# A two-layer streaming encoder on eight cores: the next group's first steps moved from layer 1's norm stage to the seam between the layers

## The chip, the cores and the metric

One Trainium2 chip, all 8 cores. Each core runs the same program on its own data: two new streams of 2048 frames and one running stream of 16 frames. Nothing is exchanged between cores. The metric is the device time of the slowest core in microseconds (us).

## The reference

`x` is (16, 2048, 1024) for the new streams and (8, 16, 1024) for the running ones. Two layers, then a last RMSNorm:

```
layer 0: z = rmsnorm(x) @ w_in0                   # 1024 -> 7 x 512: q, k, v, g_a, u_b, v_b, g_b
  s  = q.k/8 + T5 bias, chunk-causal mask, two maps per head, 4 heads
  o  = rmsnorm((softmax(s1) - lam*softmax(s2)) @ v) * 0.8 * silu(g_a)
  zv = layernorm(gelu(v_b)) ; out_b = gelu(u_b) * (causal_128x128(zv) + b_s) * silu(g_b)
  x  = x + concat(o, out_b) @ w_out0              # k, v are results too
layer 1: a, b, g = split(rmsnorm(x) @ w_in1)      # 1024 -> 3 x 1024
  c  = depthwise causal conv of width 31 of a*sigmoid(b)
  x  = x + (silu(layernorm(c)) * silu(g)) @ w_out1
y = rmsnorm(x)
```

## The kernel before, in words

The two streams of a core are cut into tiles of 128 frames, two tiles are a group, and a stream has eight groups; sixteen groups run one after the other, and then the running stream as a group of one tile. Attention of tile t looks at t + 1 tiles of keys, so groups grow over a stream and start small again with the second. `w_in0` and `w_out0` stay in SBUF; `w_in1` (eight blocks `w1c`, two buffers) and `w_out1` (four blocks `wo1c`, two buffers) are loaded anew in every group by SP.

Order is what the host program writes: `S.add(engine, fn, reads, writes)` appends an instruction (or a run of matmuls) to its engine's list, and waits are derived from the keys it reads and writes. Each engine works through its list in that order, DMAs of SP too. So where a part is emitted decides what it stands behind, on five queues at once.

A tile's layer 0 is a set of parts (`l0_parts`). `A0`: `norm_a` (ACT squares and sums, L389; POOL two small steps, L378 and L379; DVE scales into a bf16 scratch, L391). `A0b`: `norm_b` (PE eight transposes into the one bank pT, L400; DVE evacuates, L403). `A1`: K, V and Q projections (L449, eight matmuls each), copies by ACT and DVE (L467, L468, L474, L475, L481), stores of K and V by SP, transposes of q and k (L486) and their copies (L489, L490). `H`: eight steps (4 heads, 2 maps), each `QK` of the next (L575, L577, exp by ACT L580), one part of `G`, and `PV` (L595), with `POST` (L602 to L607) after each second. `G` is the spatial-gating branch: `G0`, `G3` are gates (projection, tanh L418, product L419); `G1`/`G1b` and `G2`/`G2b` are gelus (projection; ACT L423, L424; POOL L425, L426; ACT tanh L430; DVE L431); `G2c`, `G2d` the layernorm (L513 to L528), `G4`, `G4b` the spatial product (L545) and its closing (L552, L553). `FIN` (L612 to L614) closes attention, and `O0` makes the output product (transposes L620, copy L623, products L630, residual L633). `G0` is emitted ahead of the first `QK`, the other nine parts one to a step and the last after `FIN`; a first tile's `O0` stands in the second tile's second step, followed by layer 1's norm of that first tile.

Layer 1 (`l1_group`): the norms of both tiles (for the second after its `O0`), and then for each of eight channel blocks the projections (L721), POOL building the convolution's diagonals (L726), DVE and ACT gating (L731 to L739), the convolution as 124 small matmuls (L748), evacuation (L754, L755) and statistics (L759, L760). Behind it the norm stage: `stats` (L805 to L809), `norm` in two halves of four blocks (DVE L817, POOL L820, ACT L823 and L824, DVE L827, POOL L830), and `tail` (loads of `wo1c`, products L842, residual L847, last norm L851 to L856, store of y from buffer T[4:6]).

Around the change the main loop of before does this: the two `A0` of the next group are emitted inside the convolution loop (`early_hook` at the third block), the two `A0b` after `stats`, one `A1` after each half of `norm`, and then `tail`. The second tile's `O0` (`pending_O`) is emitted after layer 1's `norm_b` of the first tile. The next group's `emit_rest` begins with `G0`. Scratch of `A0` is `xs` for a first tile and `qkb` for a second.

Of the kernel before, what the change touches and what calls it, by code (L numbers as in the profile page):

```python
# [146 lines left out]
def build_program(n_prompt_tiles=NTILE, do_sample=True, nseq=2):  # L147
# [285 lines left out]
    def l0_parts(xslot, ti, sample, seq, par):  # L433
# [18 lines left out]
            return pb, pk  # L452

        if par == 0:
            a_scr, a_keys, a_sidx = xs[:, :], ["xsL", "xsH"], 0
        else:
            a_scr, a_keys, a_sidx = qkb[:, :], ["qb", "kb"], 3

        def A0():
            norm_a(xin, xk, a_scr, a_keys, a_sidx)  # L460
# [176 lines left out]
        for n, (h, c) in enumerate(hcs):  # L637
            pre = (lambda n=n: QK(*hcs[n + 1])) if n + 1 < 8 else None
            post = (lambda h=h: POST(h)) if c == 1 else None
            Hs["steps"].append((pre, (lambda h=h, c=c: PV(h, c)), post))  # L640
        return {"A": [A0, A0b, A1], "G": [G0, G1, G2, G1b, G2b, G2c, G2d, G3, G4, G4b], "H": Hs, "O": [O0]}

    def emit_A(parts):
        for p in parts:
            for f in p["A"]:
                f()

    def emit_rest(parts, after_first_O=None):
        pending = None
        for p in parts:  # L650
            Hs, G = p["H"], list(p["G"])
            G.pop(0)()
            Hs["first"]()
            for n, (pre, pv, post) in enumerate(Hs["steps"]):
                if pre is not None:
                    pre()
                if n == 1 and pending is not None:
                    pending()
                    pending = None
                    if after_first_O is not None:  # L660
                        after_first_O()
                        after_first_O = None
                if G:
                    G.pop(0)()
                pv()
                if post is not None:
                    post()
            Hs["fin"]()
            while G:
                G.pop(0)()  # L670
            if pending is not None:
                pending()
            pending = p["O"][0]
        return pending
# [2 lines left out]
        for c in range(2):  # L677
            dma("sp", w1c[:, c % 2, :], w1s_d.ap()[c], r=[("w1s", c)], w=[("w1c", c % 2)])

    def l1_group(xslots, nt, sample, seq, tile0, first, last, pending_O=None, w_prefetched=False, norm_a_done=(), early_hook=None):  # L680
        Tn = 128 * nt
        if KL1 <= 0:
            return
# [2 lines left out]
        if first and not sample:  # L686
            S.add("pool", lambda e: e.memset(uT[:, :, 0:30], 0.0), r=[("uT", c) for c in range(8)], w=[("uTh", c) for c in range(8)])
        elif sample:
            stv = T[0:30, 0:2, :].rearrange("p a b -> p (a b)")
            dma("sp", stv, sc_d.ap(), r=[("T", 0), ("T", 1)], w=[("T", 0), ("T", 1)])  # L690
            for c in range(8):
                S.add("pe", lambda e, c=c: e.transpose(pM[:, 0:30], stv[:, c * 128:(c + 1) * 128], idf[0:30, 0:30]), r=[("T", 0), ("T", 1), "idf"], w=["pM"])
                S.add("dve", lambda e, c=c: e.tensor_scalar(uT[:, c, 0:30], pM[:, 0:30], 2.0, None, ALU.mult), r=["pM", ("uT", c)], w=[("uTh", c)])
            dma("sp", c1s_d.ap()[0:14, :], sc_d.ap()[16:30, :])
        else:
            for c in range(8):
                S.add("pool", lambda e, c=c: e.tensor_copy(uT[:, c, 0:30], uT[:, c, 256:286]), r=[("uT", c)], w=[("uTh", c)])
        for k, xslot in enumerate(xslots):
            if k == len(xslots) - 1 and pending_O is not None:
                pending_O()  # L700
            if k not in norm_a_done:
                l1_norm_a(xslot, k)
            scr, sk = l1_scr(k)
# [107 lines left out]
        def p2_norm(c0):  # L811
            if True:
                cs = list(range(c0, c0 + 4))
                sets = {c: (T[:, 2 + (c % 4), 0:Tn], T[:, 2 + (c % 4), 256:256 + Tn], ("T", 2 + (c % 4))) for c in cs}
                for c in cs:
                    t1, t2, k1 = sets[c]
                    S.add("dve", lambda e, c=c, t1=t1: e.tensor_tensor(t1, yb[:, c, 0:Tn], M_, ALU.subtract), r=[("yb", c), ("PT", 0)], w=[k1])  # L817
# [52 lines left out]
    groups = []  # L870
# [19 lines left out]
        return [l0_parts(sl[k], t0 + k, False, seq, k) for k in range(2)]  # L890

    parts = None
    if groups:
        load_group(0)
        parts = make_parts(0)
        emit_A(parts)
    for gi in range(len(groups)):
# [1 line left out]
            load_group(gi + 1)  # L899
        prefetch_w1()  # L900
        sl_ = slots_of(gi)
        pend = emit_rest(parts, after_first_O=lambda: l1_norm_a(sl_[0], 0))
        seq, t0 = groups[gi]
        nxt_parts = make_parts(gi + 1) if gi + 1 < len(groups) else None

        def early():
            if nxt_parts is not None:
                nxt_parts[0]["A"][0]()
                nxt_parts[1]["A"][0]()
        p2 = l1_group(sl_, 2, False, seq, t0, first=(t0 == 0), last=(t0 + 2 >= n_prompt_tiles), pending_O=pend, w_prefetched=True, norm_a_done=(0,), early_hook=early)  # L910
        if p2 is None:
            if nxt_parts is not None:
                early()
        nxt = None
        if nxt_parts is not None:
            parts = nxt_parts
            nxt = [parts[0]["A"][1], parts[1]["A"][1], parts[0]["A"][2], parts[1]["A"][2]]
        if p2 is None:
            if nxt:
                for f in nxt:  # L920
                    f()
            continue
        p2["stats"]()
        if nxt:
            nxt[0]()
            nxt[1]()
        p2["norm"][0]()
        if nxt:
            nxt[2]()
        p2["norm"][1]()  # L930
        if nxt:
            nxt[3]()
        p2["tail"]()
    if do_sample:
        for j in range(16):
            dma("pool", VA[:, j, :, 0:128], cv_d.ap()[j * 128:(j + 1) * 128, :].rearrange("p (h d) -> p h d", h=4), w=[("VA", j)])
# [12 lines left out]
        parts = [l0_parts(sl, 16, True, 0, 0)]  # L949
        emit_A(parts)  # L950
        pend = emit_rest(parts)
        p2 = l1_group([sl], 1, True, 0, 0, first=True, last=True, pending_O=pend)
        if p2 is not None:
            p2["stats"]()
            p2["norm"][0]()
# [91 lines left out]
```

How the kernel before makes its waits and increments, by code:

```python
        def run(ename, eng):  # L124
            waited = {}
            for op in self.ops[ename]:
                for d in sorted(op.deps, key=lambda d: d.val):
                    k = id(d.sem)
                    if waited.get(k, 0) < d.val:
                        eng.wait_ge(d.sem, d.val)
                        waited[k] = d.val
                if op.fn is None:
                    continue
                ins = op.fn(eng)
                if op.dma:
                    ins.then_inc(op.sem, 16)
                elif op.needed:
                    ins.then_inc(op.sem, 1)
```

## Time and profile before

| | us |
|---|---|
| median of 2 runs | 4041.04 (4040.51 to 4041.57) |
| the profiled execution | 4046.89 |
| its span on the slowest core (core 1) | 4045.2 |
| spans of the eight cores | 4005.7 to 4045.2 |
| busy on core 1: PE, DVE, ACT, POOL | 2556.8, 1167.3, 1099.9, 1052.7 |
| granted TensorE clock, mean | 0.787 |

PE is TensorE's matmuls, PEld its weight loads, DVE VectorE, ACT ScalarE, POOL GpSimd, SPq the queue on which SP issues DMAs. A row of a timeline gives the start in us, the duration in us, engine, line, operation, output<-inputs, shapes and how many instructions it merges; in brackets is the idle time of the engine ahead of it and what ended that. A row of a group of instructions gives after the bar the busy time in us and the mean of one in ns, and then the idle time in us ahead of them. All rows are of core 1.

### The profile page before, as it was taken

What the parts mean: (1) busy time and instruction counts of PE and PEld (TensorE: products, weight loads), DVE (VectorE), ACT (ScalarE), POOL (GpSimd) and SP (SyncE); (2) the same over time, 40 slices, a digit from 0 to 9 for tenths busy, and PEclk for the clock granted to TensorE, in tenths of its full rate; (3) what the DMA queues carried; (4) which work ended last, traced back from release to release, by engine and by line L of the source; (5) the groups of instructions that cost most, each with busy time, mean ns of one, the idle gap of its engine ahead of it and who ended that gap; (6) DMA issues with size and microseconds to landing.
All of it is one profiled execution on the core that took longest, in us unless ns stands there. A gap on an engine that the chain in (4) does not pass through costs nothing.

```text
span 4045.2 us, 78472 instructions; the slowest of 8 cores (4005.7 to 4045.2 us)
## 1 busy us (share of the span) xinstructions
PE 2556.8 (63%) x30272; PEld 1695.7 (42%) x30272; DVE 1167.3 (29%) x2328; ACT 1099.9 (27%) x2457; POOL 1052.7 (26%) x1344
## 2 busy tenths in 40 slices
PE   0056666666676677766657576767776676777163
PEld 0025353444444455544434353535453544555133
DVE  0032423233332323132232323232323233222221
ACT  0021313232322324142212222231414233241131
POOL 1122322222222322222222323222222222222321
PEclk9978777787878786877868687878787886878567
DMA  9911112121201021110211111121212120211402
GB/s 132 157 50 49 68 48 68 48 69 38 79 25 61 32 69 48 49 68 32 66 44 57 45 62 46 54 63 48 68 48 69 40 76 1 69 37 49 70 24 71
DMA packets 109728, 232.41 MB, mean 57 GB/s; under 512 B 46525, under 2 KB 64605, under 8 KB 109361
## 3 DMA queue, kind: packets, MB, share of 16 engines
q1 hardware_dynamic: 60129, 205.37, 15.5%
q0 software_dynamic: 49232, 22.02, 4.8%
q8 instruction: 245, 4.01, 0.4%
q14 instruction: 122, 1.00, 0.1%
HBM read 206.18 MB, written 43.26 MB: 62 GB/s over the span
## 4 chain that ended last, share of the span: by engine, by line
PE 41%; issue 14%; DVE 13%; ACT 13%; DMA 9%; POOL 7%; SPq 1%; DVEq 1%; ACTq 1%; POOLq 0%
PE pB L748 7%; PE pS L748 6%; PE pA L721 4%; PE pS L721 4%; DMA wo1c<-wo1s_scr 3%; PE pA L449 3%; ACT PT L580 2%; PE pA L630 2%; PE pA L842 2%; PE pB L449 2%; ACT T L823 2%; PE pO L595 2%; PE pB L630 2%; POOL stt L379 2%; PE pB L721 2%
## 5 line engine op out<-in xcount | busy, mean ns | idle before, releaser
L726 POOL TENSOR_TENSOR dgc<-blk,wdwT 128x992 bf16<-128x992 f32 x136 | 265.6, 1962 | 397.2 <-PE pB L748 205.3
L449 PE MATMUL pA<-w,xnT 128*128 128x512 bf16 x792 | 290.8, 533 | 35.4 <-DVE T L552 15.9
L748 PE MATMUL pB<-uT,dgc 32*32 32x256 bf16 (+1 forms) x8432 | 274.6, 290 | 56.9 <-DVE PT L739 55.1
L595 PE MATMUL pO<-VA,PT 128*128 128x130 bf16 x2312 | 242.0, 270 | 88.5 <-ACT PT L580 88.3
L575 PE MATMUL pS<-qT,KT 64*128 64x128 bf16 x1562 | 208.0, 257 | 118.1 <-ACT PT L580 115.3
L748 PEld LDWEIGHTS pB<-uT,dgc 32*32 32x32 bf16 x8432 | 230.6, 100 | 97.1 <-issue 71.5
L449 PE MATMUL pB<-w,xnT 128*128 128x512 bf16 x792 | 259.1, 486 | 8.2 <-DVE stt L602 8.2
L748 PE MATMUL pS<-uT,dgc 32*32 32x256 bf16 (+1 forms) x8432 | 241.9, 268 | 33.7 <-DVE PT L739 32.4
L595 PEld LDWEIGHTS pO<-VA,PT 128*128 128x128 bf16 x2312 | 204.2, 124 | 135.1 <-issue 125.0
L378 POOL TENSOR_SCALAR stt<-stt 128x1 f32<-128x1 f32 (+1 forms) x132 | 25.4, 192 | 887.5 <-ACT xs L389 339.9
L580 ACT ACTIVATE PT<-pS 128x512 bf16<-128x512 f32 (+3 forms) x454 | 241.7, 535 | 45.2 <-PE pS L575 15.2
L748 PEld LDWEIGHTS pS<-uT,dgc 32*32 32x32 bf16 x8432 | 209.4, 92 | 62.5 <-issue 48.3
L721 PE MATMUL pS<-PT,w1c 128*128 128x256 bf16 (+1 forms) x1632 | 186.2, 272 | 42.6 <-ACT ysq L755 38.8
L721 PE MATMUL pA<-PT,w1c 128*128 128x256 bf16 (+1 forms) x1088 | 153.5, 304 | 70.8 <-ACT ysq L755 44.3
L575 PEld LDWEIGHTS pS<-qT,KT 64*128 64x128 bf16 x1562 | 121.5, 110 | 183.0 <-issue 162.1
L721 PEld LDWEIGHTS pS<-PT,w1c 128*128 128x128 bf16 x1632 | 154.4, 99 | 71.6 <-issue 55.1
L842 PE MATMUL pA<-wo1c,yb 128*128 128x256 bf16 x528 | 93.1, 350 | 129.2 <-DMA wo1c<-wo1s_scr 58.4
L449 PEld LDWEIGHTS pA<-w,xnT 128*128 128x128 bf16 x792 | 97.5, 128 | 170.1 <-issue 145.4
L607 ACT ACTIVATE junk<-T 128x128 bf16<-128x128 f32 x132 | 41.1, 311 | 452.7 <-DVE T L606 452.7
L575 PE MATMUL pM<-qT,KT 64*128 64x128 bf16 x750 | 111.6, 258 | 78.1 <-ACT PT L580 77.2
L732 DVE SCALAR_TENSOR_TENSOR uT<-T,pS 128x256 bf16<-128x256 f32 (+1 forms) x68 | 28.1, 414 | 451.1 <-ACT T L731 444.6
L721 PEld LDWEIGHTS pA<-PT,w1c 128*128 128x128 bf16 x1088 | 112.0, 109 | 109.2 <-issue 87.4
(190 smaller groups left out, 4236.7 us busy)
## 6 DMA issues: line engine op xcount, KB each, us to landing
w1c<-w1s_scr SPq DMA_DIRECT2D x136, 768.0 KB, 5.0
wo1c<-wo1s_scr SPq DMA_DIRECT2D x68, 512.0 KB, 4.3
xg<-x SPq DMA_DIRECT2D x32, 512.0 KB, 5.4
y<-T SPq DMA_DIRECT2D x32, 512.0 KB, 3.0
ko<-T SPq DMA_DIRECT2D x32, 256.0 KB, 2.1
vo<-T SPq DMA_DIRECT2D x32, 256.0 KB, 2.4
w<-w_in POOLq DMA_DIRECT2D x7, 1024.0 KB, 33.8
w1c<-w_in POOLq DMA_DIRECT2D x24, 256.0 KB, 9.8
```

Source lines behind the costliest of these rows:

```text
L379: S.add("pool", lambda e: e.tensor_tensor(out_ap, out_ap, nhalf[:, 0:out_ap.shape[1]], ALU.pow), r=[wk, "nhalf"], w=[wk])
L449: ins = e.matmul(pb[:, :], XT[:, dt, :], w0[:, dt, j * 512:(j + 1) * 512], start=(dt == 0), stop=(dt == 7))
L575: ins = e.matmul(o, KT[c * 64:(c + 1) * 64, h, j * 128:(j + 1) * 128], QT[c * 64:(c + 1) * 64, h, :], start=True, stop=(near is None))
L580: S.add("act", lambda e, g0=g0, g1=g1, psb=psb: e.activation(out=PT[:, ptb, g0 * 128:g1 * 128], in_=psb[:, 0:(g1 - g0) * 128], func=AF.Exp ...
L595: ins = e.matmul(po[:, c * 130:(c + 1) * 130], PT[:, ptb, j * 128:(j + 1) * 128], VA[:, j, h, :], start=(j == 0), stop=(j == ntk - 1))
L607: S.add("act", lambda e: e.activation(out=junk[:, 0:128], in_=oh_, func=AF.Square, accum_out=stt[:, 36 + h:37 + h]), r=[("T", 5)], w=[("os ...
L630: ins = e.matmul(pb[:, :], XT[:, et, :], wo0[:, et, j * 512:(j + 1) * 512], start=(et == 0), stop=(et == 7))
L721: ins = e.matmul(dst, wv[:, dt, s_, :], XN[:, dt, 0:Tn], start=(dt == 0), stop=(dt == 7))
L726: S.add("pool", lambda e: e.tensor_tensor(dgc[:, c % 2, :, :], blk31[:, :].unsqueeze(1).to_broadcast([128, 31, 32]), wdwT[:, c, :].unsquee ...
L748: ins = e.matmul(pc[32 * b:32 * b + 32, 0:Tn], dgc[32 * b:32 * b + 32, c % 2, w_, :], uT[32 * b:32 * b + 32, c, w_:w_ + Tn], start=(w_ == ...
L823: S.add("act", lambda e, c=c, t1=t1, t2=t2: e.activation(out=t2, in_=t1, func=AF.Tanh, scale=cols[:, 3, c:c + 1], bias=cols[:, 4, c:c + 1] ...
L842: ins = e.matmul(pb[:, k * 256:(k + 1) * 256], yb[:, ct, k * 128:(k + 1) * 128], wv[:, ct, :], start=(ct == 0), stop=(ct == 7))
```

## The change

Which parts are emitted where, and three buffers; no instruction is added or taken out. (1) `A0` of the next group's first tile goes into the fourth step of the current second tile (`mid_hook`). (2) A new `boundary`, run before layer 1's norms, emits: `A0b` of the next first tile, the pending `O0`, `A1` of the next first tile, layer 1's `norm_a` of the second tile, and `A0`, `A0b`, `A1` of the next second tile. Layer 1's two `norm_b` come after all of it. (3) In the norm stage stand `G0` of the next first tile after `stats`, `G1` and `G1b` after the first half of `norm`, `G3` after the second. (4) In the next group's first tile the steps then hold only `G2`, `G2b`, `G2c`, `G2d`, `G4`, `G4b`, from the first step on. (5) The scratch of `A0` is exchanged, and the norm halves use buffers T[0], T[1], T[4], T[5] instead of T[2] to T[5]. The first group of all has no `G` parts done ahead, and the last has no next group.

```diff
         if par == 0:
-            a_scr, a_keys, a_sidx = xs[:, :], ["xsL", "xsH"], 0
+            a_scr, a_keys, a_sidx = qkb[:, :], ["qb", "kb"], 0
         else:
-            a_scr, a_keys, a_sidx = qkb[:, :], ["qb", "kb"], 3
+            a_scr, a_keys, a_sidx = xs[:, :], ["xsL", "xsH"], 3
...
+                "Gpre": [G0, G1, G1b, G3], "Gpost": [G2, G2b, G2c, G2d, G4, G4b]
...
-            Hs, G = p["H"], list(p["G"])
-            G.pop(0)()
+            Hs = p["H"]
+            if k == 0 and pre_done:
+                G = list(p["Gpost"])
+            else:
+                G = list(p["G"])
+                G.pop(0)()
...
+                if n == 3 and k == len(parts) - 1 and mid_hook is not None:
+                    mid_hook()
...
+        if pre is not None:
+            pre()
         for k, xslot in enumerate(xslots):
-            if k == len(xslots) - 1 and pending_O is not None:
-                pending_O()
...
+        mid = (lambda: nxt[0]["A"][0]()) if nxt is not None else None
+        pend = emit_rest(parts, after_first_O=lambda: l1_norm_a(sl_[0], 0), pre_done=pre_done, mid_hook=mid)
+
+        def boundary():
+            if nxt is not None:
+                nxt[0]["A"][1]()
+            pend()
+            if nxt is not None:
+                nxt[0]["A"][2]()
+            l1_norm_a(sl_[1], 1)
+            if nxt is not None:
+                for f in nxt[1]["A"]:
                     f()
+        p2 = l1_group(sl_, 2, False, seq, t0, ..., pre=boundary, w_prefetched=True, norm_a_done=(0, 1))
...
+            gp = list(nxt[0]["Gpre"]) if nxt is not None else []
+            p2["stats"]()
+            if gp:
+                gp[0]()
+            p2["norm"][0]()
+            if gp:
+                gp[1]()
+                gp[2]()
+            p2["norm"][1]()
+            if gp:
+                gp[3]()
+                pre_done = True
+            p2["tail"]()
```

## Rows read from the trace of the kernel before

**Rows 1.** Windows: length; busy PE, PEld, DVE, ACT, POOL; granted clock; DMA share, GB/s.
```profile
1086.40:1122.20 35.80, 26.53 (x196) 15.89 (x194) 12.47 (x28) 19.20 (x46) 11.34 (x17) 0.76 0.28 104
...
1191.20:1259.80 68.60, 57.22 (x1204) 46.83 (x1205) 8.95 (x18) 13.31 (x36) 13.29 (x10) 0.92 0.21 71
1259.80:1293.50 33.70, 16.59 (x81) 7.74 (x79) 17.68 (x28) 15.37 (x26) 12.48 (x17) 0.75 0.18 62
...
3675.60:3739.80 64.20, 56.46 (x1202) 46.28 (x1203) 6.88 (x24) 11.24 (x32) 11.15 (x6) 0.94 0.24 76
3739.80:3762.40 22.60, 0.89 (x10) 0.57 (x8) 13.08 (x20) 12.45 (x20) 12.60 (x17) 0.61 0.16 52
```

**Rows 2.** Timeline of PE at the seam of the fifth group.
```profile
1175.23 1.01 PE L620 MATMUL pT<-idb,xs 128*128 128x128 bf16 x8 [8.16 <-POOL uT L697]
...
1180.55 2.19 PE L630 MATMUL pB<-wo,xnT 128*128 128x512 bf16 x8
1188.40 1.01 PE L400 MATMUL pT<-idb,yb 128*128 128x128 bf16 x8 [5.67 <-DVE yb L391]
1191.25 1.01 PE L721 MATMUL pA<-PT,w1c 128*128 128x256 bf16 x4 [1.83 <-DVE PT L403]
```

**Rows 3.** Groups of instructions over the whole span, shapes kept apart.
```profile
L426 POOL TENSOR_TENSOR T<-T 128x512 f32<-128x512 f32 x66 | 87.3, 1323 | 9.8
...
L430 ACT ACTIVATE T<-T 128x512 f32<-128x512 f32 x66 | 41.1, 623 | 0.6 <-POOL T L426 0.6
L425 POOL TENSOR_SCALAR T<-T 128x512 f32<-128x512 f32 x66 | 41.1, 623 | 217.8 <-ACT T L424 216.2
...
L403 DVE TENSOR_TENSOR PT<-pT,cols 128x1024 bf16<-128x1024 bf16 x33 | 40.3, 1220 | 21.9 <-PE pT L400 21.9
...
L389 ACT ACTIVATE yb<-xg 128x1024 bf16<-128x1024 f32 x33 | 34.9, 1058 | 346.2 <-DVE xg L633 346.2
...
L391 DVE TENSOR_SCALAR qkb<-xg,stt 128x1024 bf16<-128x1024 f32 x16 | 33.7, 2104 | 10.4 <-POOL stt L379 10.4
...
L431 DVE SCALAR_TENSOR_TENSOR T<-T 128x512 f32<-128x512 f32 x33 | 22.8, 692 | 46.3 <-ACT T L430 46.0
...
L633 DVE TENSOR_TENSOR xg<-xg,pB 128x512 f32<-128x512 f32 x33 | 22.7, 688 | 68.5 <-PE pB L630 68.5
...
L481 ACT ACTIVATE qkb<-pS 128x512 bf16<-128x512 f32 x33 | 19.7, 597 | 3.4 <-PE pS L449 3.4
...
L489 DVE COPY qT<-pT 128x512 bf16<-128x512 bf16 x33 | 14.0, 425 | 30.6 <-PE pT L486 30.6
...
L391 DVE TENSOR_SCALAR xs<-xg,stt 128x1024 bf16<-128x1024 f32 x17 | 12.8, 753 | 214.8 <-POOL stt L379 214.8
```

**Rows 4.** Timeline of PE in the norm stage of the fifth group.
```profile
1279.40 3.62 PE L449 MATMUL pA<-w,xnT 128*128 128x512 bf16 x8
...
1284.91 1.89 PE L449 MATMUL pS<-w,xnT 128*128 128x512 bf16 x8
...
1293.50 3.57 PE L842 MATMUL pA<-wo1c,yb 128*128 128x256 bf16 x16 [4.38 <-issue]
```

**Rows 5.** Timeline of SP's queue in the same stage.
```profile
1287.74 0.33 SPq L256 DMA_DIRECT2D vo<-T  x1
1288.12 11.21 SPq L256 DMA_DIRECT2D wo1c<-wo1s_scr  x4
```

**Rows 6.** Timeline of PE, third block of the fifth group's convolution.
```profile
1216.81 6.13 PE L748 MATMUL pB<-uT,dgc 32*32 32x256 bf16 x124 [3.67 <-DVE PT L739]
```

**Rows 7.** Timeline of DVE, first tile of the ninth group (one tile of keys).
```profile
2016.92 1.28 DVE L856 SCALAR_TENSOR_TENSOR T<-xg,stt,fgb 128x1024 f32<-128x1024 f32 x1 [5.07 <-DMA y<-T]
...
2026.73 0.69 DVE L431 SCALAR_TENSOR_TENSOR T<-T 128x512 f32<-128x512 f32 x1 [0.28 <-ACT T L430]
```

**Rows 8.** Timeline of PE, the same tile.
```profile
2038.06 0.59 PE L545 MATMUL pA<-gates,wmT 128*128 128x128 bf16 x4 [3.47 <-DVE stt L602]
```

**Rows 9.** DMA issues of the page: KB each, us from issue to landing.
```profile
y<-T SPq DMA_DIRECT2D x32, 512.0 KB, 3.0
```

More of the change, by code:

```diff
@@ L640, in l0_parts @@
             Hs["steps"].append((pre, (lambda h=h, c=c: PV(h, c)), post))
-        return {"A": [A0, A0b, A1], "G": [G0, G1, G2, G1b, G2b, G2c, G2d, G3, G4, G4b], "H": Hs, "O": [O0]}
+        return {"A": [A0, A0b, A1], "G": [G0, G1, G2, G1b, G2b, G2c, G2d, G3, G4, G4b], "Gpre": [G0, G1, G1b, G3],
+                "Gpost": [G2, G2b, G2c, G2d, G4, G4b], "H": Hs, "O": [O0]}
     def emit_A(parts):
@@ L646, in emit_A, with emit_rest @@
                 f()
-    def emit_rest(parts, after_first_O=None):
+    def emit_rest(parts, after_first_O=None, pre_done=False, mid_hook=None):
         pending = None
-        for p in parts:
-            Hs, G = p["H"], list(p["G"])
-            G.pop(0)()
+        for k, p in enumerate(parts):
+            Hs = p["H"]
[4 more added lines that the diff above has]
+                G.pop(0)()
             Hs["first"]()
@@ L678, in prefetch_w1, with l1_group @@
             dma("sp", w1c[:, c % 2, :], w1s_d.ap()[c], r=[("w1s", c)], w=[("w1c", c % 2)])
-    def l1_group(xslots, nt, sample, seq, tile0, first, last, pending_O=None, w_prefetched=False, norm_a_done=(), early_hook=None):
+    def l1_group(xslots, nt, sample, seq, tile0, first, last, pre=None, w_prefetched=False, norm_a_done=(), early_hook=None):
         Tn = 128 * nt
@@ L813, in p2_norm @@
                 cs = list(range(c0, c0 + 4))
-                sets = {c: (T[:, 2 + (c % 4), 0:Tn], T[:, 2 + (c % 4), 256:256 + Tn], ("T", 2 + (c % 4))) for c in cs}
+                sets = {c: (T[:, (0, 1, 4, 5)[c % 4], 0:Tn], T[:, (0, 1, 4, 5)[c % 4], 256:256 + Tn], ("T", (0, 1, 4, 5)[c % 4])) for c in cs}
                 for c in cs:
@@ L892, in build_program @@
     parts = None
+    pre_done = False
     if groups:
@@ L901, in build_program @@
         sl_ = slots_of(gi)
-        pend = emit_rest(parts, after_first_O=lambda: l1_norm_a(sl_[0], 0))
         seq, t0 = groups[gi]
[L904 to L920, printed above, removed]
-                    f()
[L922 to L933, printed above, removed]
+        nxt = make_parts(gi + 1) if gi + 1 < len(groups) else None
+        mid = (lambda: nxt[0]["A"][0]()) if nxt is not None else None
[9 more added lines that the diff above has]
+                for f in nxt[1]["A"]:
+                    f()
+        p2 = l1_group(sl_, 2, False, seq, t0, first=(t0 == 0), last=(t0 + 2 >= n_prompt_tiles), pre=boundary, w_prefetched=True, norm_a_done=(0, 1))
+        pre_done = False
+        if p2 is not None:
+            gp = list(nxt[0]["Gpre"]) if nxt is not None else []
[11 more added lines that the diff above has]
+            p2["tail"]()
+        parts = nxt
     if do_sample:
@@ L951, in build_program @@
         pend = emit_rest(parts)
-        p2 = l1_group([sl], 1, True, 0, 0, first=True, last=True, pending_O=pend)
+        p2 = l1_group([sl], 1, True, 0, 0, first=True, last=True, pre=pend)
         if p2 is not None:
```

## The prediction

> **What bounds the kernel now.** I read the times of the cores first, then the windows by stage, the timeline of each engine over one group (the fifth of sixteen, which fills 1086 to 1306 us), the groups of instructions for durations, and the queue of SP. No engine is full: in the attention steps of a group's first tile (H0) PE is busy 26.5 of 35.8 us, in the convolution 57.2 of 68.6, in the norm stage behind it 16.6 of 33.7 [rows 1]. What sets the time is therefore the sequence of waits, stage by stage, and I price the change at each stage in that order. The last group shows two stages without any work for a next group: its convolution takes 64.2 and its norm stage 22.6 [rows 1].
>
> The fourth place is the seam between the layers. The reader is to see in [rows 2] that PE waits 8.16 us for the second tile's gated row, then makes the two output products (the second ends at 1180.55 + 2.19 = 1182.74), waits 5.67 for the norm of that tile, transposes, waits 1.83 and begins layer 1 at 1191.25. From 1182.74 to there it is 8.5 us.
>
> **The seam, later by 20.6 us a group.** The wait of 8.16 stays: on PE only the next tile's eight transposes stand ahead of the blocked ones, in the place of the eight of layer 1's first tile, and everything else comes behind. After 1182.74 the new order is one chain:
> - K, V and Q of the next first tile: three projections of 1.89 (PE has just been working) [rows 4], 5.7.
> - Then the scaled copy of the next second tile must be made. ACT copies Q (0.60, with hand-over 0.8), squares the current second tile (1.06, with its sum read out 1.15), and only then begins the norm of the next second tile [rows 3]. Such a norm costs 5.67 less the residual addition of 0.69 ahead of it and a hand-over, 4.8 [rows 2, 3]: its scaling on DVE took 2.10 where POOL was building the convolution's diagonals and 0.75 where it wasn't [rows 3], and here POOL begins to build just then, as before. Sum 6.7.
> - Eight transposes 1.01 [rows 2], their evacuation 1.22 [rows 3], hand-overs: 2.5.
> - K, V and Q of the next second tile after that idle time: 1279.40 to 1286.80, 7.4, as the same three took after a wait [rows 4].
> - Copy of Q 0.8, transposes 0.8, two copies of 0.43 out of the one bank for transposes [rows 3]: 2.4.
> - Both tiles of layer 1 through that bank, one after the other. From transposes to release it was 1188.40 to 1191.25, 2.85 [rows 2]; with full-clock transposes about 2.1. I take 2.2 each, 4.4.
>
> That is 29.1 against 8.5, so +20.6. Low end: scaling at 0.75, all products at 1.89: +17.3. High end: the first three products 7.4, the second three at 3.62 each, the last step 2.85 twice: +27.1.
>
> **Convolution, earlier by 5.5.** The two early norms go. Before the third block PE waits 3.67 and then runs the block in 6.13 [rows 6]; at most half of that goes to a lower clock, so 3.67 + 3.06 = 6.7 at the most. The last group, without them, is 68.6 - 64.2 = 4.4 shorter [rows 1]. I take 5.5.
>
> **Norm stage, earlier by 6.8.** Out go four sets of transposes and six projections; in come three projections and their gates. Two things happen. First, SP: the first load of the output weights now starts at 1288.12, right behind the store of V, which waited for ACT [rows 5]; PE begins the output products at 1293.50 after 4.38 idle [rows 4]. With the stores of K and V in the seam, that load is issued in the convolution. Second, DVE, in order: the second half of the norm begins with a subtraction that stands behind the product closing the gelu (L431). That one waits for POOL's two steps 0.62 and 1.32 and ACT's tanh 0.62, and takes 0.69 itself: 3.3 [rows 3], and 1.0 for POOL's last product of the first half and the hand-overs. So the stage is the bare 22.6 plus 4.3, 26.9, and 33.7 - 26.9 = 6.8. The first gate hides behind the reciprocal and the table load, the last gate ends behind the output product's start; if neither hid, 1.4 would come back. Bounds: -11.1 (bare) and -4.4 (only the load's wait goes).
>
> **H0, earlier by 5.0.** Three projections leave, 5.7 to 10.9 us of PE by the two durations [rows 4]. But PE isn't all that holds this stage. In a group with one tile of keys PE waits 3.47 for the spatial product at 2038.06 [rows 8], whose chain begins with L431 at 2026.73 [rows 7]. In the new order the gelu of V comes in the first step, but its last product writes the buffer from which the output is stored: DVE waits until 2016.92 for the first store, takes 1.28 [rows 7], and the second store needs 3.0 more [rows 9]. So the chain starts at about 2021.5 instead of 2026.73, 5.2 earlier, and the steps behind it follow. With many keys the same in-order waits (ACT's sum of squares behind DVE, DVE behind POOL) give some of the products' time back; I take 5.0 for all, with ends 0 and -10.9.
>
> **The early norm in the second tile's fourth step, later by 2.4.** ACT's square (1.15) stands ahead of a tanh, and DVE's scaling ahead of the product behind that tanh. An undisturbed norm is 4.8 - 1.35 = 3.45 long; the tanh and its hand-over that it displaces are 0.8, so DVE is 2.6 late, and later attention steps wait for DVE through ACT. Ends 0 and +4.0; I take 2.4.
>
> **Sum.** Fourteen groups: 20.6 + 2.4 - 5.0 - 5.5 - 6.8 = +5.7, together 80. The first group has no shorter H0: +10.7. The last has no next group: -5.0, and +2.5 for layer 1's first tile, now transposed behind the second: -2.5. In all +88 us, made on an execution of 4046.9 with a span of 4045.2; I add it to the median of 4041.0: 4129. About 2% (81 us) is what a measurement of this kernel tells from no change, so the forecast lies at that edge.
>
> **Rivals.**
> - The moved projections are pure PE time (not slower). H0 then loses three at the mean of 1.89 and 3.62, 8.3; the norm stage falls to its bare 22.6 (-11.1); the seam stays at its low end. 17.3 + 2.4 - 8.3 - 11.1 - 5.5 = -5.2 a group, -73, with +3 and -6 for the ends: 3965. It decides from the point where the gelu's chain ends before the second half's subtraction is due. For it: PE is idle 33.7 - 16.6 = 17.1 in that stage [rows 1]. Against it: the chain of 3.3 [rows 3] begins only when ACT has passed the first half. 0.15.
>
> The Trainium skill, Perfetto Trace Analysis, section Optimization Strategy, says that a kernel whose busiest engine changes by regime may gain from interleaving the regimes; that is this rival. The trace bears out the idle PE, but no row shows an idle DVE, ACT and POOL queue order at the same place.
>
> - The seam alone is cheap: DVE's scaling comes before POOL's building and PE keeps its clock, +17.3, the rest as forecast: +2.4 a group, 34 + 7 - 3: 4079. For it: 0.75 and 1.89 are measured [rows 3, 4]; against it: both were met after other work. 0.25.
> - PE at half clock through the seam, +27.1: +12.2 a group, 171 + 17 - 3: 4226. It decides when the waits between the short bursts lower the clock each time; the row with 3.62 after a wait, and then 1.89, shows it for one product of three [rows 4]. 0.15.
>
> By the Trainium skill, TensorE: Matmul & The Clock Gate, section HAM oscillation, bursts shorter than the waits between them start at the lower clock every time, which is this last rival; the trace agrees for the first product of a burst only.
>
> - The forecast: 0.45.
>
> **How the numbers follow.** Faster by over 2%, below 3960: about half of the first rival, 0.07. Slower by over 2%, above 4122: the clock rival and some 0.32 of the forecast's 0.45, 0.47. Within 2%: the rest, 0.46. The range goes from 4000, which leaves most of the first rival out, to 4215, which leaves about half of the last.
>
> **What would show it.** In the windows of the changed kernel: from the end of the second output product to layer 1 some 29 us instead of 8.5, with the idle 8.16 before its blocked transposes still there; the convolution near 63 and no wait of 3.67 at its third block; the norm stage near 27, ended by POOL's last product and not by a load; in it the subtraction of the second half starting behind L431; H0 near 31. I am wrong if the six projections in the seam take PE's time alone (that stretch under 22), or if the norm stage comes to 23.

## The result, and the profile after

The changed kernel takes 4148.8 us against 4042.8 for the kernel before on the same chips: a ratio of 1.027, 95% interval 1.0238 to 1.0302, so it is slower. The profiled execution has a span of 4143.9 on its slowest core, 98.7 more than before. All views below show the slowest core of their run: core 1 before, core 2 after.

The table gives each stage as a mean over the second to the fifteenth group, worked out from the starts and ends of PE's rows in the timeline of each group.

| stage | before | after | difference | predicted |
|---|---|---|---|---|
| H0, first tile's attention | 36.6 | 35.4 | -1.3 | -5.0 |
| H1, second tile's attention | 45.3 | 44.7 | -0.6 | +2.4 |
| wait for the gated row, output product | 16.3 | 16.3 | 0 | 0 |
| seam, from there to layer 1 | 8.2 | 29.3 | +21.1 | +20.6 |
| convolution | 68.9 | 63.9 | -4.9 | -5.5 |
| norm stage | 34.2 | 25.9 | -8.3 | -6.8 |
| output product of layer 1 | 12.4 | 12.9 | +0.5 | 0 |
| group | 221.8 | 228.4 | +6.6 | +5.7 |

The first group is 10.4 longer, the last 4.6 shorter: 14 x 6.56 + 10.4 - 4.6 = 97.6 of the 98.7 by which the spans differ. As a mean over all eight cores the norm stage before is 33.6 (33.2 to 34.2 by core), so it falls by 7.7, and the group goes from 220.9 to 227.8; every other stage lies within 0.5 of the table.

Windows of the changed kernel's fifth group, in this order: H0, H1, seam, convolution, norm stage (columns as in [rows 1]).

```profile
1121.59:1157.73 36.14, 22.63 (x171) 15.52 (x174) 12.25 (x29) 16.80 (x41) 10.60 (x16) 0.67 0.27 102
1157.73:1203.73 46.00, 34.56 (x236) 20.80 (x238) 16.12 (x35) 19.70 (x44) 13.11 (x18) 0.71 0.00 1
1220.15:1249.49 29.34, 16.35 (x88) 7.96 (x88) 11.59 (x14) 5.65 (x10) 5.94 (x6) 0.77 0.10 36
1249.49:1313.32 63.83, 56.21 (x1200) 46.06 (x1202) 6.10 (x16) 11.19 (x32) 11.15 (x6) 0.95 0.27 93
1313.32:1339.19 25.87, 5.72 (x25) 2.13 (x24) 14.43 (x21) 15.08 (x25) 14.49 (x19) 0.65 0.00 1
```

Against [rows 1] PE has 3.9 us less work in H0 (22.63, before 26.53) but the stage is no shorter here; in the norm stage PE has lost 10.9 us of work and the stage 7.8.

PE's timeline in the seam of that group, which answers to [rows 2]; the second output product ends at 1220.15.

```profile
1212.33 1.01 PE L620 MATMUL pT<-idb,xs 128*128 128x128 bf16 x8 [8.15 <-POOL uT L704]
...
1219.98 1.89 PE L449 MATMUL pA<-w,xnT 128*128 128x512 bf16 x8
...
1223.44 1.89 PE L449 MATMUL pS<-w,xnT 128*128 128x512 bf16 x8
...
1232.03 1.01 PE L400 MATMUL pT<-idb,xs 128*128 128x128 bf16 x8 [5.15 <-DVE xs L391]
1234.90 3.19 PE L449 MATMUL pA<-w,xnT 128*128 128x512 bf16 x7 [1.86 <-DVE xnT L403]
1237.89 2.61 PE L449 MATMUL pB<-w,xnT 128*128 128x512 bf16 x8
1240.34 1.89 PE L449 MATMUL pS<-w,xnT 128*128 128x512 bf16 x8
1243.23 0.61 PE L486 MATMUL pT<-idb,qkb 128*128 128x128 bf16 x8 [1.00 <-ACT qkb L481]
1244.85 0.61 PE L400 MATMUL pT<-idb,yb 128*128 128x128 bf16 x8 [1.01 <-DVE KT L490]
1246.93 1.01 PE L400 MATMUL pT<-idb,yb 128*128 128x128 bf16 x8 [1.48 <-DVE PT L403]
1249.49 1.87 PE L728 MATMUL pA<-PT,w1c 128*128 128x256 bf16 x8 [1.55 <-DVE PT L403]
```

The old wait of 8.15 is untouched, and every step behind it hangs on the one before. The wait of 5.15 is the norm of the next second tile, whose scaling on DVE comes behind the current tile's:

```profile
1228.35 0.75 DVE L391 TENSOR_SCALAR yb<-xg,stt 128x1024 bf16<-128x1024 f32 x1 [0.60 <-POOL stt L379]
1229.69 2.20 DVE L391 TENSOR_SCALAR xs<-xg,stt 128x1024 bf16<-128x1024 f32 x1 [0.59 <-POOL stt L379]
```

POOL builds the diagonals beside it, from 1229.48 on:

```profile
1229.48 4.11 POOL L733 TENSOR_TENSOR dgc<-blk,wdwT 128x992 bf16<-128x992 f32 x2
```

In the norm stage DVE's timeline shows the step that was predicted: the second half's subtraction (L824) stands behind the product that closes the gelu (L431), and that costs 3.75 idle and 0.69.

```profile
1330.50 0.69 DVE L431 SCALAR_TENSOR_TENSOR gates<-T 128x512 bf16<-128x512 f32 x1 [3.75 <-ACT T L430]
1331.11 2.48 DVE L824 TENSOR_TENSOR T<-yb,PT 128x256 f32<-128x256 bf16 x4
```

PE's first output product there, which answers to [rows 4], is now released by POOL's last product and no longer by a load; SP's queue shows that load (four merged) starting back in the convolution, unlike [rows 5].

```profile
1339.19 1.22 PE L849 MATMUL pB<-wo1c,yb 128*128 128x256 bf16 x5 [16.93 <-POOL yb L837]
```

```profile
1286.56 59.58 SPq L256 DMA_DIRECT2D wo1c<-wo1s_scr  x4
```

And H0: two waits for the softmax's exponentials and, in place of [rows 8], one of 3.22 for the spatial product, in PE's timeline.

```profile
1126.52 0.44 PE L575 MATMUL pS<-qT,KT 64*128 64x128 bf16 x4 [3.90 <-ACT PT L580]
...
1140.07 0.38 PE L575 MATMUL pS<-qT,KT 64*128 64x128 bf16 x4 [3.80 <-ACT PT L580]
...
1147.82 0.58 PE L545 MATMUL pA<-gates,wmT 128*128 128x128 bf16 x4 [3.22 <-DVE stt L602]
```

### The profile page after: what moved, and what is told of

It reads as the page before. It is cut to its first block, busy times and chain, and to the rows that moved or that the text cites. A ratio compares the mean times of both kernels' runs of the same rounds, so it can differ in the third digit from the quotient of the medians.

```text
span 4143.9 us, 78568 instructions; the slowest of 8 cores (4107.6 to 4143.9 us)
## 1 busy us (share of the span) xinstructions
PE 2497.1 (60%) x30155; PEld 1686.3 (41%) x30272; DVE 1172.9 (28%) x2328; ACT 1107.5 (27%) x2457; POOL 1051.1 (25%) x1344
## 4 chain that ended last, share of the span: by engine, by line
PE 45%; DVE 13%; issue 12%; ACT 12%; POOL 8%; DMA 7%; SPq 1%; DVEq 1%; ACTq 1%; POOLq 0%
PE pS L755 6%; PE pB L755 6%; PE pS L728 4%; PE pB L449 4%; PE pA L728 4%; PE pA L449 3%; ACT PT L580 2%; PE pB L849 2%; PE pO L595 2%; PE pA L630 2%; ACT T L830 2%; PE pB L630 2%; DVE stt L603 2%; POOL stt L379 1%; ACT ysq L762 1%
## 5 line engine op out<-in xcount | busy, mean ns | idle before, releaser
L595 PE MATMUL pO<-VA,PT 128*128 128x130 bf16 x2312 | 252.2, 278 | 114.2 <-ACT PT L580 114.1
L449 PE MATMUL pA<-w,xnT 128*128 128x512 bf16 x742 | 243.0, 482 | 84.3 <-DVE gates L419 46.4
L755 PE MATMUL pS<-uT,dgc 32*32 32x256 bf16 (+1 forms) x8432 | 265.1, 283 | 34.5 <-DVE PT L746 32.7
L849 PE MATMUL pB<-wo1c,yb 128*128 128x256 bf16 x528 | 95.8, 358 | 298.2 <-POOL yb L837 269.9
L755 PEld LDWEIGHTS pS<-uT,dgc 32*32 32x32 bf16 x8432 | 228.1, 98 | 68.0 <-issue 50.1
L755 PE MATMUL pB<-uT,dgc 32*32 32x256 bf16 (+1 forms) x8432 | 236.7, 264 | 3.2 <-issue 3.2
L449 PE MATMUL pB<-w,xnT 128*128 128x512 bf16 x756 | 232.2, 460 | 7.9 <-issue 5.9
L755 PEld LDWEIGHTS pB<-uT,dgc 32*32 32x32 bf16 x8432 | 201.6, 91 | 33.5 <-issue 17.1
L849 PEld LDWEIGHTS pB<-wo1c,yb 128*128 128x128 bf16 x528 | 63.7, 125 | 334.2 <-issue 314.5
L449 PEld LDWEIGHTS pA<-w,xnT 128*128 128x128 bf16 x792 | 88.3, 116 | 199.9 <-issue 155.6
```

Source lines behind the costliest of these rows:

```text
L449: ins = e.matmul(pb[:, :], XT[:, dt, :], w0[:, dt, j * 512:(j + 1) * 512], start=(dt == 0), stop=(dt == 7))
L595: ins = e.matmul(po[:, c * 130:(c + 1) * 130], PT[:, ptb, j * 128:(j + 1) * 128], VA[:, j, h, :], start=(j == 0), stop=(j == ntk - 1))
L755: ins = e.matmul(pc[32 * b:32 * b + 32, 0:Tn], dgc[32 * b:32 * b + 32, c % 2, w_, :], uT[32 * b:32 * b + 32, c, w_:w_ + Tn], start=(w_ == ...
L849: ins = e.matmul(pb[:, k * 256:(k + 1) * 256], yb[:, ct, k * 128:(k + 1) * 128], wv[:, ct, :], start=(ct == 0), stop=(ct == 7))
```

## The experiments

Four questions: what the moved gates and gelu bring (e1, e2, e7), what the order in the seam costs (e4, e9), whether the gains in convolution and norm stage needed the move at all (e3, e5, e6, e8), and what a version with all of it is worth (e10 to e12). Stage figures are means as in the table above.

**e1: the changed kernel without its steps in the norm stage.**

```diff
-            gp = list(nxt[0]["Gpre"]) if nxt is not None else []
+            gp = []
```

> The changed kernel with the three pre-steps (G0, G1 with G1b, G3) left in the first tile's attention steps, as before the change; the seam and the early norm stay as changed. Theory (in-order waits hold H0, so taking three projections out of it was worth little): the norm stage falls from 25.9 to about 22.6, H0 returns from 35.4 to about 36.6, net 2 us a group earlier, some 30 us in all: about 4120. Rival (the projections are PE time that H0 got rid of, the seam's cost is all there is): H0 grows by 5 or more, net 2 us a group later: about 4175.

Measured: 4163.7, 1.0278 of before (1.0239 to 1.0317), about the same as the change. The norm stage falls to 22.3, the bare length of [rows 1], but H0 grows by 1.1, as the theory had it, and H1 by 2.9, which neither theory nor rival had. The steps pay what they cost; the gain that was put into H0 alone lies mostly in H1.

**e2: the gelu's closing product behind the second norm half.**

```diff
                 gp[1]()
-                gp[2]()
             p2["norm"][1]()
             if gp:
+                gp[2]()
                 gp[3]()
```

> The changed kernel with one part moved: G1b (tanh and closing product of the first gelu) is emitted behind the second half of the norm instead of ahead of it. Theory (DVE's queue order: the second half's subtraction stands behind L431, which waits for POOL and ACT): the norm stage falls from 25.9 to about 23, some 40 us in all: about 4110. Rival (the stage is held by ACT and POOL work as such): the norm stage stays within 1 us of 25.9, the time at 4149.

Measured: 4121.7, 1.0191 (1.0154 to 1.0227). The norm stage falls from 25.9 to 24.4. The order on DVE was a cause, but not of all the 3.6 above the bare stage. POOL's timeline shows most of the 2.1 that are left: the two gelu steps on POOL still stand ahead of the second half's products (L827). These begin 16.4 after the stage's start, in e1 14.6.

```profile
1310.96 0.68 POOL L425 TENSOR_SCALAR T<-T 128x512 f32<-128x512 f32 x1
1311.78 1.26 POOL L426 TENSOR_TENSOR T<-T 128x512 f32<-128x512 f32 x1
1313.00 2.95 POOL L827 TENSOR_TENSOR T<-T,PT 128x256 f32<-128x256 f32 x4
```

**e3: the kernel before with the norm of the next first tile in the second tile's fourth step, and nothing else moved (the two scratches are exchanged for it).**

```diff
+                if n == 3 and k == len(parts) - 1 and mid_hook is not None:
+                    mid_hook()
...
-                nxt_parts[0]["A"][0]()
                 nxt_parts[1]["A"][0]()
```

> The kernel before with only the early norm of the next first tile moved from the convolution's third block to the fourth step of the second tile (and the two scratches exchanged for it). Theory as predicted: H1 2.4 us longer, the convolution 2.5 us shorter, no net: about 4042. Rival (the norm fits beside the attention steps, since H1 of the changed kernel came out 0.6 us shorter): H1 unchanged, the convolution 2.5 us shorter: about 4005.

Measured: 4075.4, 1.0082 (1.0058 to 1.0106). H1 is 2.2 longer, but the convolution falls by 0.6 only: one norm left in the third block makes PE wait and run that block slowly, where [rows 6] had two. PE's timeline, a block without and the block with it:

```profile
1216.68 3.58 PE L750 MATMUL pS<-uT,dgc 32*32 32x256 bf16 x124
1226.47 5.24 PE L750 MATMUL pB<-uT,dgc 32*32 32x256 bf16 x124 [2.34 <-DVE PT L741]
```

**e4: in the changed kernel's seam, both norms ahead of the first tile's K, V and Q.**

```diff
             if nxt is not None:
+                l1_norm_a(sl_[1], 1)
+                nxt[1]["A"][0]()
                 nxt[0]["A"][2]()
-            l1_norm_a(sl_[1], 1)
-            if nxt is not None:
-                for f in nxt[1]["A"]:
-                    f()
+                nxt[1]["A"][1]()
+                nxt[1]["A"][2]()
+            else:
+                l1_norm_a(sl_[1], 1)
```

> The changed kernel with the parts of the seam in another order, nothing added or removed: layer 1's norm of the second tile and the early norm of the next second tile are emitted ahead of the next first tile's projections instead of behind them. Theory (the seam is a chain in which 6.7 us go to ACT and DVE work queued behind the projections' copies): from the end of the second output product to layer 1 it falls from 29.3 to about 23.5, some 85 us in all: about 4063. Rival (the seam is the PE time of six projections and its transposes): it stays within 1 us of 29.3, the time at 4149.

Measured: 4096.0, 1.0128 (1.0096 to 1.016). The seam falls from 29.3 to 26.4, half of what was expected. DVE's timeline shows where the rest stays: the slow scaling, still beside the diagonals, now stands ahead of the copies of K and V, and the transposes of q and k wait 2.50 for them (the third row is PE's).

```profile
1213.42 2.20 DVE L391 TENSOR_SCALAR xs<-xg,stt 128x1024 bf16<-128x1024 f32 x1 [0.58 <-POOL stt L379]
1215.54 0.68 DVE L468 CAST qkb<-pA 128x512 bf16<-128x512 f32 x1
...
1216.37 0.61 PE L486 MATMUL pT<-idb,qkb 128*128 128x128 bf16 x8 [2.50 <-DVE qkb L468]
```

**e5: the kernel before, two loads issued earlier.** `load_wo(j)` is the old line of the load; the first two calls stand behind the convolution loop.

```diff
+        wo_early = not sample
+        if wo_early:
+            load_wo(0)
+            load_wo(1)
...
             for j in range(4):
-                dma("sp", wo1c[:, j % 2, :], wo1s_d.ap()[j], r=[("wo1s", j)], w=[("wo1c", j % 2)])
+                if j >= 2 or not wo_early:
+                    load_wo(j)
```

> The kernel before, with one edit: the loads of the first two output-weight blocks of layer 1 are issued right behind the convolution, ahead of the stores of K and V on SP's queue. The prediction put the norm stage of before down partly to this: the load starts at 1288.12 behind the store of V, and PE begins the output products after 4.38 idle. Theory: that wait goes and nothing else takes its place, so the norm stage falls by 4.4 of 34.2 in each of fifteen groups, some 66 us, about 3975. Rival: POOL's last product of the second norm half ends almost as late, and the stage falls by 1 or less, about 4030. The change got this load early as a by-product, so the first outcome says that its gain in the norm stage needed no projections to be moved.

Measured: 3956.9, 0.9792 of before (0.9752 to 0.9832): faster, though not surely by 2%. The norm stage falls from 34.2 to 29.5, and the output product behind it from 12.4 to 10.4, which wasn't expected. In place of the 4.38 of [rows 4], PE's timeline has

```profile
1273.14 2.81 PE L851 MATMUL pA<-wo1c,yb 128*128 128x256 bf16 x16 [0.54 <-issue]
```

So 4.7 of the 8.3 that the change gained in this stage (4.1 of 7.7 as a mean over the cores) needed no projection to move.

**e6: the kernel before, its early norms emitted a few instructions later.**

```diff
-            if c == 2 and early_hook is not None:
-                early_hook()
...
             elem_u(c)
+            if c == 2 and early_hook is not None:
+                early_hook()
```

> The kernel before, with one edit: the two early norms of the next group are emitted in the convolution's third block behind that block's gating instead of ahead of it. Theory: they cost the convolution only because ACT and DVE work in order and the gating of the block stands behind them; behind it they lie beside the block's convolution on PE, so the convolution falls by some 4.9 a group, the whole of what the change got there, 70 us, about 3970. Rival: the scaling on DVE beside POOL's building of the diagonals takes its 2.1 us wherever it stands, and the wait moves to the fourth block: 1 us a group or less, about 4030.

Measured: 3956.2, 0.978 (0.9734 to 0.9826), again not surely by 2%. The convolution falls from 68.9 to 63.2, more than in the changed kernel. PE's third and fourth blocks, against 6.13 and the wait of 3.67 in [rows 6]:

```profile
1190.38 3.58 PE L748 MATMUL pB<-uT,dgc 32*32 32x256 bf16 x124
1197.76 3.58 PE L748 MATMUL pS<-uT,dgc 32*32 32x256 bf16 x124
```

The scaling still takes 2.20 beside POOL, but the gating of the next block (L732) follows it in time, in DVE's timeline:

```profile
1191.66 2.20 DVE L391 TENSOR_SCALAR qkb<-xg,stt 128x1024 bf16<-128x1024 f32 x1 [0.57 <-POOL stt L379]
1195.28 0.42 DVE L732 SCALAR_TENSOR_TENSOR uT<-T,pS 128x256 bf16<-128x256 f32 x1 [1.43 <-ACT T L731]
```

**e7: the changed kernel, its six parts in H0 spread over all eight steps.**

```diff
-                "Gpost": [G2, G2b, G2c, G2d, G4, G4b]
+                "Gpost": [G2, lambda: None, G2b, G2c, G2d, lambda: None, G4, G4b]
```

> The changed kernel, with one edit: an empty step behind G2 and one ahead of G4, so that the six parts that are left for a first tile cover all eight steps as the ten of before did. In the changed kernel PE waits 3.2 at the spatial product in the sixth step's place, since its chain over POOL and DVE starts with the gelu in the first step and isn't done. Theory: the wait goes, H0 falls by 2 to 3 a group, 4148 becomes about 4110. Rival: H0 is held by DVE's in-order work for attention (POST) and not by that wait, which then turns up elsewhere: 0, about 4148.

Measured: 4102.1, 1.0143 (1.0105 to 1.0181). H0 falls from 35.4 to 31.7. PE's timeline of the fifth group has the spatial product without a wait; as a mean over the fourteen groups that wait falls from 3.5 to 1.3.

```profile
1135.85 0.63 PE L545 MATMUL pA<-gates,wmT 128*128 128x128 bf16 x4
```

**e8: the edits of e5 and e6 together, on the kernel before.** No other edit.

> The kernel before with both edits of the two runs on it: the loads of the output weights behind the convolution, and the two early norms behind the third block's gating. No projection is moved into the seam. Theory (both waits are independent of each other and of the seam): the sum of both, some 9.3 a group, 136 us, about 3905. Rival: what the convolution saves is lost again in the norm stage to a lower granted clock or to POOL's last product: about 3960.

Measured: 3881.5, 0.9599 (0.9563 to 0.9635). Convolution 63.5, norm stage 29.5, seam 8.2 as before. The gains nearly add up: 163 us, where each edit alone brought 88. The output product of layer 1 is at 12.0 again, in e5 it took 10.4.

**e9: e8, and one tile in the seam.** Of the next group only the first tile moves; its norm is emitted behind `emit_rest`. `A1` is cut into the projections with their copies (index 2, `seam_hook`) and the transposes of q and k (index 3, `seam_t`). The two scratches are exchanged, as in the change. In the norm stage stand `A0b` of the second tile, then its projections between the halves and its transposes of q and k behind them.

```diff
+            nxt_parts[0]["A"][0]()
+            seam, seam_t = nxt_parts[0]["A"][2:4]
...
+        def pend():
+            pend0()
+            if nxt_parts is not None:
+                nxt_parts[0]["A"][1]()
...
                 l1_norm_a(xslot, k)
+            if k == len(xslots) - 1 and seam_hook is not None:
+                seam_hook()
...
         projc(0)
+        if seam_t is not None:
+            seam_t()
```

> Half of the change's move, on the kernel before with the two edits of the run called e8: of the next group only the first tile goes into the seam. Its norm is emitted behind the second tile's last attention step, its transposes behind the pending output product, its K, V and Q projections between layer 1's norm of the second tile and that tile's transposes, and its transposes of q and k behind layer 1's first projections. The second tile stays in the norm stage, where its transposes of q and k now come behind the second norm half. Theory of the seam: what made it 21 us longer was the chain of the second moved tile and the one bank for transposes, and not the projections as such; three projections of 1.9 fit into the wait of 5.7 for layer 1's norm, so the seam grows by about 2 (8.2 to 10.1), and the norm stage falls by 5 (29.5 to 24.5): 3 a group, 45 us, about 3836. Rival: projections in the seam cost their own time there, 5.7 or more, and the norm stage gives back only as much: 3881 or above.

Measured: 3847.2, 0.9468 (0.9404 to 0.9532). Seam 9.4, norm stage 24.0, convolution 61.4. Three projections in the seam cost 1.2: PE's timeline shows them where it had waited for layer 1's norm.

```profile
1126.44 1.01 PE L621 MATMUL pT<-idb,xs 128*128 128x128 bf16 x8 [11.14 <-DVE PT L403]
...
1135.93 1.89 PE L449 MATMUL pA<-w,xnT 128*128 128x512 bf16 x8 [1.70 <-DVE xnT L403]
...
1143.19 1.91 PE L724 MATMUL pA<-PT,w1c 128*128 128x256 bf16 x16 [1.48 <-DVE PT L403]
```

But the wait before the output product grew from 8.7 to 11.6, which no theory had. DVE's timeline says why: the moved scaling waited for POOL, and the evacuation that frees the one bank for transposes stood behind it.

```profile
1124.34 0.82 DVE L391 TENSOR_SCALAR qkb<-xg,stt 128x1024 bf16<-128x1024 f32 x1 [2.44 <-POOL uT L698]
1125.08 1.21 DVE L403 TENSOR_TENSOR PT<-pT,cols 128x1024 bf16<-128x1024 bf16 x1
```

**e10: e8, no tile moved, two other orders in the seam.** FIN calls its argument behind its two small POOL steps.

```diff
-            Hs["fin"]()
-            while G:
-                G.pop(0)()
+            Hs["fin"](lambda: [f() for f in G])
...
                 pending_O()
+                if not sample:
+                    dgbuild(0, [("xnT", 1)])
+                    dgbuild(1)
```

> The run called e8 with two other edits in the seam that move no projection: the spatial branch's closing (G4b) is emitted inside FIN, behind its two small POOL steps, and POOL builds the diagonals of the first two blocks behind the copy of the blocked transposes instead of behind layer 1's norm of the second tile. Theory: the wait of 8.7 between the last attention product and the blocked transposes falls by 1.9, since POOL's last product there stands behind four DVE instructions that could run while DVE waits for POOL; and the scaling of that norm, 2.12 on DVE beside POOL's building, falls to 0.75, so the seam is 1.4 shorter. Together 3.3 a group over fifteen, some 50 us, about 3831. Rival: POOL's building now slows the copies and additions of the output product on DVE, or the chain through ACT and POOL is as long: at most half, 3856 or above.

Measured: 3800.7, 0.9356 (0.925 to 0.9461). The seam falls to 6.7 (scaling 0.75), the wait to 7.7, half of what was expected; H1 falls by 1.7 and the output product of layer 1 by 1.4 (by 2.3 and 0.7 as means over the cores), which wasn't expected. In H1 it is the same edit in the first tile's FIN, by its place; no run separates it.

**e11: e9 and e10 together.**

> The edits of the two runs called e9 and e10 together, on the kernel before. Theory: the 1.9 ahead of the blocked transposes and the 3 from one tile in the seam add up; the faster scaling is worth little here, since the three projections then fill that wait: 5 a group, 75 us below e8, about 3806. If all three add up, 3786; if the two moves stand in each other's way in the seam, no better than the better of e9 and e10, about 3831.

Measured: 3799.4, 0.9367 (0.9297 to 0.9437), no better than e10: seam 9.4, the wait 10.7.

**e12: e11 with the moved norm cut in two.** `fin_hook` is its square and two POOL steps, `A0x` its scaling, now behind layer 1's `norm_b` of the first tile.

```diff
+            if fin_hook is not None and p is parts[-1]:
+                G.append(fin_hook)
...
         def pend():
+            if nxt_parts is not None:
+                nxt_parts[0]["A0x"]()
             pend0()
```

> The run called e11 with one edit: the norm of the next first tile is cut in two. Its sum of squares and the two small POOL steps are emitted inside FIN, ahead of POOL's last product there, and its scaling on DVE behind the evacuation of layer 1's first transposes instead of ahead of it. In e9 the scaling waited for POOL and that evacuation stood behind it on DVE, so the bank for transposes came free late and the blocked transposes began 2.9 later than in e8. Theory: the order on DVE alone did that; with the evacuation first, the blocked transposes begin as in e10 (10.7 becomes 7.7), the seam stays at 9.4: 3 a group, 45 us, about 3755. Rival: POOL's two more steps inside FIN, or a scaling beside POOL's copies, delay the blocked copy as much: about 3800.

Measured: 3758.9, 0.9261 (0.918 to 0.9342). The wait is 8.0 again and the seam 9.6. So where that norm was emitted was the cause of e9's loss. The edit moves both its small POOL steps and its scaling, and no run separates the two. DVE's timeline has the evacuation first now:

```profile
1124.35 1.22 DVE L410 TENSOR_TENSOR PT<-pT,cols 128x1024 bf16<-128x1024 bf16 x1
1125.48 1.02 DVE L398 TENSOR_SCALAR qkb<-xg,stt 128x1024 bf16<-128x1024 f32 x1
```

This interval overlaps that of e10, and the group is only 1.0 shorter (204.3, 205.3): of what one tile in the seam gains in the norm stage (5.4), the seam takes 2.9 and the output product 2.0 back. Two of its fourteen groups also have a convolution of 69.7 and 72.1, where the other twelve have 60.9 to 62.6. The work is the same, but the granted clock is 0.84 and 0.80 there and 0.97 or 1.00 in the other twelve; why it fell stays open. The window of the longer one:

```profile
930.66:1002.77 72.11, 64.77 (x1211) 50.57 (x1212) 8.96 (x19) 12.28 (x34) 11.84 (x8) 0.80 0.24 82
```

As a mean over all eight cores the group is 2.4 shorter than in e10 (202.6, 205.0), and every time of e12 (3742 to 3777) lies below every one of e10 (3794 to 3866), though on another chip. Both intervals end below 0.947, so both beat the kernel before; traces and times favour e12, the intervals leave it open.

## Why the prediction was right, and where it was not

**The seam: right, 21.1 for 20.6.** Step by step in the fifth group, with the predicted figure behind: projections 5.2 (5.7); to the end of the scaling 6.6 (6.7); transposes and evacuation to the next product 3.0 (2.5); second three projections 7.3 (7.4); copies through DVE's last 2.5 (2.4); both tiles of layer 1 4.8 (4.4). By e9 and e12 projections in the seam need not cost their own time: one tile's, between layer 1's norm and its transposes, lengthen the seam by 1.2 against e8 and by 2.9 in e12 against e10, while two tiles ahead of layer 1 cost 21. How much of the 21 is the chain and how much PE's own work isn't separated: PE is busy 16.4 of the 29.3, and e4, which shortens the chain alone, took back 2.9.

**The convolution: right in size, 4.9 for 5.5, and the cause is shown by e3 and e6.** But nothing in the move was needed for it.

**The norm stage: right in mechanism, 8.3 for 6.8.** The load's wait (e5) and the stage above the bare length (e1, 22.3) are both as said. The wait behind L431 measures 3.75 + 0.69 = 4.4 against 4.3, but e2 took only 1.5 off by moving that product away, since the POOL steps of the same chain stayed ahead of the second half. The stage bare and with the steps is 22.3 and 25.9; 3.6 and not 4.3 was their cost.

**H0, -5.0: the step that failed.** It measured -1.3. The prediction said that the chain of the gelu starts 5.2 earlier "and the steps behind it follow", and took the stage to be shorter by about as much. The chain did start earlier: in the ninth group L431 comes 12.8 after the start of the stage, before 20.0, held by the store as predicted. DVE's timeline there:

```profile
2088.31 0.69 DVE L431 SCALAR_TENSOR_TENSOR T<-T 128x512 f32<-128x512 f32 x1 [3.37 <-DMA y<-T]
```

What the prediction left out is that the spatial product moves forward too: between the gelu's start and that product there were six steps before and four after, so PE reached it early. In the fifth group it waited 3.22 for it, where the kernel before has, in PE's timeline, no wait:

```profile
1119.18 0.63 PE L545 MATMUL pA<-gates,wmT 128*128 128x128 bf16 x4
```

As a mean over the fourteen groups PE's wait for this product is 0.9 before and 3.5 after, its waits for the softmax are 8.5 and 11.1, and all its idle time in H0 is 10.5 and 14.8: new waits took 4.3 of the 5.6 us of work that left PE. e7 puts the six steps back and gains 3.6, of which 2.2 are this wait and 0.9 the softmax's. H0 is then 4.9 below the kernel before, about what the prediction had priced.

**The early norm, +2.4: its own cost is right (e3, 2.2), but H1 fell by 0.6.** By e1 the steps in the norm stage took 2.9 off the second tile, which the prediction had in no term. Some 1.0 of it is a wait of PE's projections for the first tile's closing product (L552): as a mean over the groups 1.0 in e1 and before, and none in the changed kernel, where that product comes in H0. The rest stays open. H0 and H1 together came to -1.9 for -2.6: that the two errors nearly cancel is luck.

**The rivals.** "Pure PE time" fell: the seam is above its low end and H0 gave 1.3, not 8.3. By the Trainium skill, Perfetto Trace Analysis, section Optimization Strategy, regimes with different busy engines may gain from interleaving; here the traces agree for one tile's projections put into a wait of PE (e12 against e10: 5.4 out of the norm stage, 2.9 into the seam), and not for two tiles ahead of layer 1 (8.3 out of the norm stage, 21.1 into the seam). "The seam alone is cheap" fell by the 2.20 of L391. "Half clock through the seam" fell: the second three projections ran at 3.19, 2.61 and 1.89, not 3.62 each, and the seam's granted clock is 0.77. Neither condition given for being wrong was met: the seam isn't under 22, and the norm stage isn't at 23 but at 25.9. Of the signs given for being right, H0 near 31 did not come.

**The time.** The sum was 88 and the spans differ by 98.7: a group is 0.9 longer than forecast, of which the H0 step is the largest part and the norm stage works against it. The forecast lay at the edge of 2%, and these 11 us put the result past it.

## What to carry to other kernels

A stage gets shorter by several means at once when work moves out of it; try the cheapest alone, such as a load issued ahead of two stores or a helper emitted behind an instruction instead of ahead of it. Two such moves were worth 4.0% here, while the change that had them as a by-product lost 2.7%. In these runs work put into a wait was cheap only where it depended on nothing that the wait depends on and each engine's queue still met its urgent instruction first (e9 and e12); and when steps are taken out of a list that is spread over other work, the distance between a producer and its consumer shrinks as well (H0 and e7).

## What the runs showed of the hardware that was not expected

**A product on DVE doubled beside POOL, too.** In e10 the normalising product of FIN (f32, both inputs in SBUF) took 1.50 instead of 0.69 and ended 0.54 after POOL's product beside it. These 0.8 are most of the 0.9 by which the wait fell short of the expected 1.9. DVE's timeline in e8, then DVE's and POOL's in e10:

```profile
1132.61 0.69 DVE L612 TENSOR_TENSOR T<-T,stt 128x512 f32<-128x512 f32 x1 [2.26 <-POOL stt L379]
```

```profile
1109.01 1.50 DVE L614 TENSOR_TENSOR T<-T,stt 128x512 f32<-128x512 f32 x1 [0.57 <-POOL stt L379]
```

```profile
1108.81 1.16 POOL L553 TENSOR_TENSOR xs<-T,gates 128x512 bf16<-128x512 f32 x1
```

The Trainium skill, SBUF — State Buffer, section Who interferes with whom, says that a DVE instruction with two SBUF inputs contends with a GpSimd instruction that reads SBUF, and that this contention is an exclusive lock; the two rows of e10 agree with that.

**Work in the seam went with a higher clock behind it.** Windows of e8's fifth group, seam and convolution:

```profile
1144.60:1153.11 8.51, 1.02 (x9) 0.80 (x9) 4.03 (x3) 1.15 (x2) 4.82 (x4) 0.80 0.00 1
1153.11:1216.89 63.78, 56.15 (x1203) 46.04 (x1204) 9.05 (x18) 13.28 (x36) 12.88 (x10) 0.95 0.28 93
```

The same of e9's:

```profile
1133.78:1143.19 9.41, 6.23 (x41) 3.11 (x38) 6.47 (x6) 2.94 (x5) 4.83 (x4) 1.00 0.16 58
1143.19:1204.11 60.92, 53.30 (x1211) 44.46 (x1212) 8.95 (x19) 12.22 (x34) 11.84 (x8) 1.00 0.28 97
```

With PE busy 6.2 of 9.4 us instead of 1.0 of 8.5, its granted clock stayed at the full 2.4 GHz through seam and convolution, and PE needed 53.3 us instead of 56.2 for the convolution. All fourteen groups show it: in e9 the seam is at 1.00 and the convolution at 0.97 or 1.00, in e8 they are at 0.63 to 0.82 and 0.94 to 0.97. A busier seam doesn't do it alone: in the changed kernel PE is busy 16.35 of 29.34 there, with waits between, the seam is at 0.77 and the convolution at 0.95. Over all groups that stage is 2.0 shorter (63.5, 61.4), though e9 also has one early norm less in it; by the rows of e6 such a norm makes no block wait where it stands there. The prediction had only weighed a loss of clock from work moved into the seam.
